# A transformer layer's key stage fed without the norm's inverse deviation

## The edit

The input of the key stage is no longer divided by the deviation. With d the deviation of a token, the stage before gets (x - mean)/d * a + b. Now it gets (x - mean) * a + b * d, which is d times that, and 1/d is applied to what comes out. `inverse` is 1/d as a tile. It goes on the rotation tables (all rotated keys), on the latent, on small, on the values vc, vs, vw as VectorE takes them out of their banks, on `us` and on `res`; a copy of the tables' own columns is kept without it for the queries. The latent that feeds the norm of its own for DSA's keys, kv_lone, is read from the bank.

The order changes too. The four query pairs stand ahead of kc; kw, vs and vw move back; the compressor's product stands ahead of vs; the turns of the values go behind the first scores; logit 2 has one gate pair ahead of it, not two; index logits use banks 3 and 1. The slots of `MORE_RAW` come in at other units.

```diff
+    names += [(n, i) for i in range(4) for n in ("qb", "qa")]
+    names += [("kv", "kc")] + [("gm", 1, i, s) for i in range(2) for s in range(2)]
+    names += [("kv", "vc")] + [("gm", 1, i, s) for i in range(2, 4) for s in range(2)]
+    names += [("kv", "kw")] + [("gm", 0, i, s) for i in range(2) for s in range(2)]
+    names += [("w1", t, i) for i in range(4) for t in range(2)]
+    names += [("kv", "vs")] + [("gm", 0, i, s) for i in range(2, 4) for s in range(2)] + [("kv", "vw")]
...
-    "xa": (U[("kv", "small")] + RAW + 4, 4),
+    "xa": (U[("kv", "small")] + RAW + 7, 4),
     "inputs": (U[("kv", "vw")] + RAW + 8, 10),
-    "sources": (U[("w1", 0, 0)] + RAW + 17, 4),
-    "tmp": (U[("br", 1, 0, 0)] + RAW + 21, 4),
-    "merged": (U[("mo", 0, 0)] + RAW + 25, 1),
+    "sources": (U[("kv", "vw")] + RAW + 18, 4),
+    "tmp": (U[("kv", "vw")] + RAW + 26, 4),
+    "merged": (U[("kv", "vw")] + RAW + 46, 1),
...
# GpSimd
+            pool.wait_ge(rope_loaded, 16)
+            nc.gpsimd.tensor_copy(cs_own[:, :, :], cs_tab[:, :, OWN]).then_inc(consts_ready, 1)
...
-            pool.wait_ge(t_ready, DC)
-            residual(0, xa[:, :, OWN])
             pool.wait_ge(u_ready, 2 * DC)
             tt(us[:, :, :], u_hi[:, :, OWN].bitcast(F32), u_lo[:, :, OWN].bitcast(F32), ALU.add).then_inc(us_ready, 1)
+            pool.wait_ge(us_ready, 1)
+            pool.wait_ge(inverse_ready, 1)
+            by_inverse = inverse[:, OWN].unsqueeze(1).to_broadcast([P, DC, T])
+            tt(us[:, :, :], us[:, :, :], by_inverse, ALU.mult).then_inc(us_ready, 1)
+            residual(0, xa[:, :, OWN])
...
             compress_input(0)
+            compress_input(1)
+            unit_lo(U[("kv", "vs")])
             unit_lo(U[("kv", "vw")])
-            compress_input(1)
...
# TensorE, from ks to the values' turns
             kv_unit("ks")
-            pe.wait_ge(us_ready, 1)
+            pe.wait_ge(us_ready, 2)
             for i in range(2):
-                own_unit(U[("qi", i)], bank[2], us, i, DC, NI * HD)
-            pe.wait_ge(kv_evac, KV_NTH["small"])
-            kv_unit("kc")
+                own_unit(U[("qi", i)], bank[7], us, i, DC, NI * HD)
+            query_pair(0)
...
+            for i in range(1, 4):
+                query_pair(i)
+            pe.wait_ge(kv_evac, KV_NTH["small"])
+            kv_unit("kc")
...
                     if h == 2:
                         gate_pair(1, 0)
-                        gate_pair(1, 1)
                     pe.wait_ge(relu_done, h - 1)
...
+            gate_pair(1, 1)
+            pe.wait_ge(kv_evac, KV_NTH["ks"])
+            kv_unit("vc")
             gate_pair(1, 2)
             gate_pair(1, 3)
+            pe.wait_ge(kv_evac, KV_NTH["kc"])
+            kv_unit("kw")
...
             gate_pair(0, 3)
+            pe.wait_ge(kv_evac, KV_NTH["kw"])
+            kv_unit("vw")
...
+                if i == 0:
+                    turn_values(0)
+                    turn_values(1)
...
# ScalarE, inputs(1, 2) and the key stage
-                        act.wait_ge(t_ready, k + 1)
+                        act.wait_ge(*((centred, k + 1) if k < POOL_CHUNKS else (centred_here, k + 1 - POOL_CHUNKS)))
...
+                    if p:
+                        copy(tmp_u[k % 4][:, :], xa[:, k, :], scale).then_inc(ub_ready, 1)
...
+            act.wait_ge(units_done, U[("qi", 1)] + 1)
+            copy(strip[0][:, :NI * HD], bank[7][:, :NI * HD]).then_inc(strip_ready, 1)
             kv_copy("ks")
...
+            hi_until(U[("kv", "vc")])
+            kv_copy("kc")
+            hi_until(U[("kv", "kw")])
...
# VectorE
+            centre(POOL_CHUNKS)
+            centre(POOL_CHUNKS + 1)
+            dve.wait_ge(std_ready, 1)
             for k in range(DC):
-                tt(xa[:, k, :], xa[:, k, :], tmp[3][:, :], ALU.mult).then_inc(t_ready, 1)
+                dve.wait_ge(ub_ready, DC + k + 1)
+                nc.vector.scalar_tensor_tensor(out=tmp_u[k % 4][:, :], in0=tmp[3][:, :], scalar=aff[:, 1, k:k + 1], in1=tmp_u[k % 4][:, :],
+                                               op0=ALU.mult, op1=ALU.add).then_inc(shifted, 1)
+                if k:
+                    input_lo(1, k - 1)
+                if k < 2:
+                    centre(POOL_CHUNKS + 2 + k)
+                if k == DC - 2:
                     ahead(U[("out", 2, DC - 1)])
+            input_lo(1, DC - 1)
+            nc.vector.reciprocal(inverse[:, OWN], tmp[3][:, OWN]).then_inc(inverse_ready, 1)
+            nc.vector.reciprocal(inverse[:, :S - T], tmp[3][:, :S - T]).then_inc(inverse_ready, 1)
+            dve.wait_ge(inverse_ready, 2)
+            dve.wait_ge(units_done, U[("kv", "lat")] + 1)
+            tt(kvl[:, :], bank[1][:, :], inverse[:, :], ALU.mult).then_inc(keys_scaled, 1)
...
+            tt(cs_tab[:, :, :], cs_tab[:, :, :], inverse[:, :].unsqueeze(1).to_broadcast([P, 2, S]), ALU.mult).then_inc(keys_scaled, 1)
...
+            def value_rows(name, to):
+                dve.wait_ge(units_done, U[("kv", name)] + 1)
+                tt(to[:, :], bank[KV_BANK[name]][:, :], inverse[:, :], ALU.mult).then_inc(v_evac, 1)
+
+            while rounds[0] < 3:
+                top_round()
+            value_rows("vc", vc)
+            while rounds[0] < 9:
+                top_round()
+            rotate_key("kw", roped[1][:, :])
             while rounds[0] < 12:
                 top_round()
...
+            value_rows("vs", v_t[0])
+            value_rows("vw", v_t[1])
```

More of the change, by code:

```diff
@@ L293, in decoder_layer @@
             sem(n) for n in ("consts_ready", "row_ready", "c_spread", "c_ready", "ada_done", "mod_ready"))
-        ub_ready, uh_ready, u_ready, t_ready, centred, centred_here = (
-            sem(n) for n in ("ub_ready", "uh_ready", "u_ready", "t_ready", "centred", "centred_here"))
+        ub_ready, uh_ready, u_ready, shifted, centred, centred_here = (
+            sem(n) for n in ("ub_ready", "uh_ready", "u_ready", "shifted", "centred", "centred_here"))
+        inverse_ready, keys_scaled, v_evac = (sem(n) for n in ("inverse_ready", "keys_scaled", "v_evac"))
         silu_done, hmul_done, hh_done, h_ready = (sem(n) for n in ("silu_done", "hmul_done", "hh_done", "h_ready"))
@@ L487, in compress_input @@
                 else:
-                    pool.wait_ge(kv_evac, KV_NTH["vc"])
+                    pool.wait_ge(v_evac, V_NTH["vc"])
                 pool.wait_ge(cmp_zeroed, t + 1)
@@ L694, in _ @@
                             last.then_inc(units_done, 1)
-            pe.wait_ge(kv_evac, KV_NTH["vw"])
-            for n in range(2):
-                for t in range(KT):
-                    last = nc.tensor.transpose(bank[1 - n][:, t * P:(t + 1) * P], v_t[n][:, t * P:(t + 1) * P], ident)
-                last.then_inc(v_turned, 1)
+            pe.wait_ge(v_evac, V_NTH["vc"])
+            kv_unit("vs")
             pe.wait_ge(q_roped, 3)
@@ L718, in _, with turn_values @@
             gate_pair(0, 3)
+            pe.wait_ge(kv_evac, KV_NTH["kw"])
+            kv_unit("vw")
+            def turn_values(n):
+                if n == 0:
+                    pe.wait_ge(v_evac, V_NTH["vs"])
+                else:
+                    pe.wait_ge(v_evac, V_NTH["vw"])
+                    pe.wait_ge(cmp_read, 5)
+                for t in range(KT):
+                    last = nc.tensor.transpose(V_BANK[n][:, t * P:(t + 1) * P], v_t[n][:, t * P:(t + 1) * P], ident)
+                last.then_inc(v_turned, 1)
             def scores(p):
@@ L942, in inputs @@
                         hi(k - 1)
+                    if p and k == DC - 2:
+                        ahead(U[("out", 2, DC - 1)])
                 if p:
@@ L998, in _ @@
             nc.scalar.activation(tmp[3][:, :], tmp[3][:, :], ACT.Sqrt).then_inc(std_ready, 1)
-            ahead(U[("out", 2, DC - 1)])
             inputs(1, 2)
@@ L1009, in _ @@
             act.wait_ge(units_done, U[("kv", "small")] + 1)
-            ahead(U[("kv", "small")])
-            for n in range(2):
-                copy(small2[:, n * T:(n + 1) * T], bank[0][:, OWN])
             copy(tmp[0][:HD, :], bank[0][:HD, :])
             swap(tmp[2], bank[0], HD).then_inc(kv_evac, 1)
-            act.wait_ge(units_done, U[("kv", "lat")] + 1)
-            ahead(U[("kv", "lat")])
-            copy(kvl[:, :], bank[1][:, :])
-            nc.scalar.activation(kvsq[:, :], bank[1][:, :], ACT.Square).then_inc(kv_evac, 1)
+            act.wait_ge(keys_scaled, 1)
+            nc.scalar.activation(kvsq[:, :], kvl[:, :], ACT.Square).then_inc(kv_evac, 1)
+            ahead(U[("kv", "small")])
             def kv_copy(name):
@@ L1070, in _ @@
             swap(tmp[7], bank[2], P).then_inc(kv_up_read, 1)
-            copy(v_a[:, :, :], bank[6][:, :KT * HD].rearrange("p (t d) -> p t d", t=KT)).then_inc(kv_up_read, 1)
-            kv_copy("vw")
+            copy(v_a[:, :, :], bank[1][:, :KT * HD].rearrange("p (t d) -> p t d", t=KT)).then_inc(kv_up_read, 1)
             act.wait_ge(units_done, U[("w1", 1, 3)] + 1)
```

(10 more changed lines are left out.)

123 lines of the change are left out of this document (50 added, 73 removed).

## What the kernel has to compute

```python
f1 = swiglu(modulate(x, sh1, sc1), ffn1_w_in[l], ffn1_w_out[l])
x = layer_norm(ALPHA * x + 0.5 * g1[:, None, :] * f1, ln1_g[l], ln1_b[l])
h = modulate(x, sh2, sc2) @ w_mix_in[l]
qa, kv_lat, qi, ki, wi, qb, kv6, gb, gm = jnp.split(h, split_points, axis=-1)
ya = dsa_mixer(qa, kv_lat, qi, ki, wi, kv_norm_g[l], w_kv_up[l], pos)
yb = nsa_mixer(qb, kv6, gb, ...)
merged = gate_a * (ya @ w_br_a[l]) + gate_b * (yb @ w_br_b[l])
x = layer_norm(ALPHA * x + g2[:, None, :] * (merged @ w_mix_out[l]), ln2_g[l], ln2_b[l])
f2 = swiglu(modulate(x, sh3, sc3), ffn2_w_in[l], ffn2_w_out[l])
x = layer_norm(ALPHA * x + 0.5 * g3[:, None, :] * f2, ln3_g[l], ln3_b[l])
```

## Where the time went without the edit

| | |
|---|---|
| median of 3 executions | 612.03 us (610.7 to 612.74) |
| profiled execution | 611.5 us; its span on the slowest core 609.5 us |
| spans of the 8 cores | 606.5 to 609.5 us |
| TensorE busy | 570.4 us, 94% |
| VectorE, ScalarE, GpSimd busy | 334.8, 206.9, 35.7 us |
| loads | 142.63 MB, mean 234 GB/s |
| busy tenths of the DMA engines, 40 slices of 15 us | 8999953856675776676679233509688999999991 |

### One profiled run, no edit

The page is one execution under the profiler, slowest core; times in us unless marked ns, Lnnn a source line. Parts: engine busy times, 40 slices in busy tenths (PEclk is TensorE's granted clock), DMA queues, the critical chain, the costliest instruction groups (busy, mean ns, idle before and its releaser), DMA issues.

```text
span 609.5 us, 7048 instructions; the slowest of 8 cores (606.5 to 609.5 us)
## 1 busy us (share of the span) xinstructions
PE 570.4 (94%) x2731; PEld 401.5 (66%) x2731; DVE 334.8 (55%) x530; ACT 206.9 (34%) x319; POOL 35.7 (6%) x42
## 2 busy tenths in 40 slices
PE   4988999999999999999999999589999999899994
PEld 2866788888888888888888878367555546433421
DVE  3666545755566565566557468785659783210002
ACT  3334553122232332212322233466344474331200
POOL 0000000000000000000000000324560000000000
PEclk9999999999999999999999999879999999999999
DMA  8999953856675776676679233509688999999991
GB/s 251 276 288 335 331 197 116 268 183 227 213 215 195 241 239 207 184 233 201 213 220 299 93 110 114 166 3 305 203 277 279 324 334 322 328 330 324 324 326 69
DMA packets 40069, 142.63 MB, mean 234 GB/s; under 512 B 4578, under 2 KB 4834, under 8 KB 40036
## 3 DMA queue, kind: packets, MB, share of 16 engines
q1 hardware_dynamic: 40036, 142.18, 73.1%
HBM read 141.90 MB, written 0.26 MB: 233 GB/s over the span
## 4 chain that ended last, share of the span: by engine, by line
PE 79%; DMA 8%; DVE 7%; ACT 3%; issue 2%; SPq 0%; DVEq 0%; ACTq 0%
PE bank L524 19%; PE bank L525 18%; PE bank L526 18%; PE bank L547 14%; DMA raw<-stream 5%; DMA xa<-x_t 2%; DVE ada L1228 1%; ACT w_hi L901 1%; PE bank L691 1%; DMA ada<-w_ada_t 1%; PE bank L782 1%; PE bank L762 1%; PE bank L819 1%; PE bank L558 1%; PE bank L741 1%
## 5 line engine op out<-in xcount | busy, mean ns | idle before, releaser
L1205 DVE TENSOR_TENSOR w_lo<-raw,w_hi 128x1024 fp32r<-128x1024 f32 x71 | 86.8, 1225 | 122.9 <-ACT w_hi L901 122.8
L901 ACT ACTIVATE w_hi<-raw 128x1024 fp32r<-128x1024 f32 x75 | 79.1, 1057 | 188.0 <-PE bank L526 173.5
L524 PE MATMUL bank<-u_hi,w_hi 128*128 128x512 f32 x336 | 131.6, 392 | 0.7 <-ACT tmp L957 0.7
L525 PE MATMUL bank<-u_lo,w_hi 128*128 128x512 f32 x336 | 131.0, 390 | 0.0
L526 PE MATMUL bank<-u_hi,w_lo 128*128 128x512 f32 x336 | 130.9, 390 | 0.0
L1228 DVE SCALAR_TENSOR_TENSOR ada<-ada,c_act 128x1024 f32<-128x1024 f32 x72 | 86.4, 1219 | 8.2 <-ACT c_act L948 7.1
L524 PEld LDWEIGHTS bank<-u_hi,w_hi 128*128 128x128 f32 x336 | 63.1, 188 | 17.6 <-issue 3.6
L526 PEld LDWEIGHTS bank<-u_hi,w_lo 128*128 128x128 f32 x336 | 63.1, 188 | 13.3
L525 PEld LDWEIGHTS bank<-u_lo,w_hi 128*128 128x128 f32 x336 | 63.1, 188 | 12.9
L524 PE MATMUL bank<-h_hi,w_hi 128*128 128x512 f32 x176 | 69.2, 393 | 1.2 <-DVE h_lo L1285 1.1
L525 PE MATMUL bank<-h_lo,w_hi 128*128 128x512 f32 x176 | 68.7, 390 | 0.0
(11 more groups left out here) (266 smaller groups left out, 623.3 us busy)
## 6 DMA issues: line engine op xcount, KB each, us to landing
raw<-stream SPq DMA_DIRECT2D x127, 512.0 KB, 8.9
ada<-w_ada_t SPq DMA_DIRECT2D x72, 512.0 KB, 6.0
raw_inputs<-stream SPq DMA_DIRECT2D x20, 512.0 KB, 18.4
raw_xa<-stream SPq DMA_DIRECT2D x16, 512.0 KB, 14.6
raw_hidden<-stream SPq DMA_DIRECT2D x12, 512.0 KB, 14.0
raw_sources<-stream SPq DMA_DIRECT2D x8, 512.0 KB, 18.5
raw_tmp<-stream SPq DMA_DIRECT2D x8, 512.0 KB, 17.8
xa<-x_t SPq DMA_DIRECT2D x8, 256.0 KB, 12.2
```

The costliest lines, as they stand in the source:

```text
L524: mm(psum[:, :], hi[:, w], x_hi[:, k, :], start=k == 0, stop=False)
L525: mm(psum[:, :], hi[:, w], x_lo[:, k, :], start=False, stop=False)
L901: return nc.scalar.activation(to, of, ACT.Copy, scale=scale)
L1205: tt(lo[:, :], raw[SLOT[u]][:, :], hi[:, :].bitcast(F32), ALU.subtract).then_inc(lo_ready, 1)
```

## Measured

Faster: a run takes 0.85% less time than it did.

The changed kernel takes 606.93 us (median of 4 executions, 606.48 to 607.72), against 612.03 for the kernel before (610.7 to 612.74). The ratio is 0.9915 with a 95% interval of 0.9892 to 0.9939, so it is some 5.1 us or 0.85% faster. In some executions the cores of a die show a lower mean clock than the others and the kernel takes longer (one of 687.99 us for the kernel before), so these are left out here, and the mean spans further down are over the cores with a mean clock of 0.984 or above.

What follows compares the result with a forecast made beforehand. TensorE bounds the kernel, except for the norm's pause and 8.2 us of load waits at the end. TensorE gains 4.6 + 1.0 - 1.8 - 0.5 = 3.3 us; loads ending 8.3 earlier decide: 603.7 us, range 599.5 to 609.0.

Steps and rivals of the forecast that it cites:

- Pause, 4.1 of gain: Norm ahead of the key stage: TensorE's first key product starts at 394.7, not 398.76, 4.1 us earlier.
- The pair's own wait, 0.5: Key products before 407.81: the pair loses a wait of some 0.5 us, as u_lo of the last chunk comes earlier.
- Value turns 1.0 and the wait for the window values 0.5: Around the first scores: transposes of selected and window values move behind them, 1.0 gained; waiting for VectorE's window values costs 0.5.
- Relu wait, 1.8: Ahead of logit 2: with one gate pair there, TensorE newly waits 1.8 us for ScalarE's relu; bounds 0.7 and 2.5.
- Sum at the first scores, 3.3: TensorE's net gain from norm and key stage when the first scores begin: 3.3 us, bounds 1.5 to 5.5.
- Loads 8.3 earlier: End of the stream: loads end at 587.7 instead of 596, as all units through 142 have landed by 507.9.
- the slot of unit 143: Ring's limit behind attention: this unit goes out at 507.9 (509.4 + 1.8 - 3.3), where before it was 509.96.
- The later of two decides: End of the kernel: TensorE alone would end 11.5 us earlier, the stream 8.3; the later, the stream, sets the time.
- the bound by TensorE alone (600.0): Last product bound by TensorE again, through faster loads or a shorter relu wait: gain up to 12, 600.0 us; chance 0.17.
- The slower case: GpSimd holds VectorE, compressor's values come late and TensorE stands at w1; 616 us if v_evac is at 463; chance 0.07.
- the missing head start (608.7): Loads don't go out early, each unit missing at 508 costs 1.6 us; only TensorE's 3.3 arrive: 608.7 us; chance 0.10.
- the sign that I had named: DMA share well under 0.95 in 414 to 472 would show that the loads' head start is missing.

Runs made afterwards that it cites:

- root in PSUM: Changed kernel with the root of the variance written to a PSUM bank and read there by VectorE's fused operations and reciprocals; mean span 599.2 ± 1.0 us.
- light end: Kernel before and changed kernel, each with the last 16 units loading half their bytes; mean spans 600.4 ± 0.8 and 599.7 ± 1.0 us.

## Looking back

### Why the prediction was right, and where it was not

The forecast was 603.7 us, a gain of 8.3; measured were 606.93 and 5.1. The sign and the mechanism hold: a shorter pause, a new wait for the relu, and the rest of the gain from loads that end earlier. TensorE's part (0.8 for 3.3) and the loads' part (4.9 for 8.3) were both forecast too large.

- *Pause, 4.1 of gain: missed.* It is 3.1. One op of VectorE held by GpSimd was the late bound (395.1, a gain of 3.7), and I chose an earlier value. Two fused instructions were held, and 3.1 lies outside the bounds. The experiment with the root in PSUM returns 1.15 us of pause (6.88 to 5.73), and with it the gain would have been 4.2.
- *The pair's own wait, 0.5:* I read the 0.50 of the earlier trace rows as a wait, and it is that product's length; it began 0.54 us behind the one before it, where 0.23 is usual, so on core 4 the wait was 0.3. From the first key product to the index query the gain is 0.3 in the mean, but by core between 1.2 gained and 0.4 lost, as the clock that fell in the norm's pause came back early or late (9.7 us after the last sum on core 0, 12.9 on core 7). The three cores that gained most here had the lower clock afterwards.
- *Value turns 1.0 and the wait for the window values 0.5: right,* the latter 0.42.
- *Relu wait, 1.8: right in place, 1.91.* What was left out stands behind it: 0.5 us more in the second logits, since ScalarE's second relu is late too, and 1.6 us of lower clock on three cores, 0.6 in the mean. On the five cores without it the terms give -1.0 + 1.91 + 0.5 + 0.42 = 1.8, and measured are 2.0.
- *Sum at the first scores, 3.3: missed.* It is 0.8; the bounds (1.5 to 5.5) didn't hold it. No bound counted the clock behind the relu wait, but the five cores without it gained only 1.1, so the pause and the second logits alone put it outside.
- *Loads 8.3 earlier: missed; 4.9 after the last sum.* Of the forecast, 2.1 was the slot of unit 143 and 6.2 the backlog. The slot came 0.2 later: the formula (509.4 + 1.8 less TensorE's gain) is right, but with 0.9 in it instead of 3.3 it gives 510.3, and 510.3 is the mean measured. That is 2.3 of the 3.4 us missed, and behind it are the pause (1.0), the clock (0.6), the second logits (0.5) and the pair (0.2); the relu's wait itself was in the sum. The backlog gave 5.1 of its 6.2, and part of that is luck. The queue moved 31.8 units in 414 to 472 (mean of the cores), not 34.7, for the share was not near 1.0. Of these 2.9 units 0.5 came back in the next 36 us at some 330 GB/s, and 1.5 because unit 143 went out 2.4 us later than forecast, which gave the queue that time to catch up: one miss hid half of another. Which unit's slot makes the second trough I did not test.
- *The later of two decides: right.* Loads still end the wait on seven of eight cores after. And TensorE also frees the slots: 2.5 us more at the first scores brought 2.7 at the end.

Of the rivals, the bound by TensorE alone (600.0) would have been the light end's 204.4, 2.4 us earlier than measured, so some 604.5; the profiled execution shows it on core 1 alone. The Trainium skill, HBM Reference, "Specifications (TRN2)", gives a core some 358 GB/s. The trace's long stretches stay below it (336 GB/s in the 38 us of core 3 above), and only single stretches of 4 us reach it (364 on core 1). The slower case did not come: GpSimd's input of the compressor began at 448.30 and took 6.41, and TensorE stood nowhere near it. For the missing head start (608.7) the sign that I had named did appear, a share of 0.89 and not 0.95, but the head start came all the same, 5.1 of 6.2 us; it was TensorE's 3.3 us that this rival kept and that fell short. The sign was a bad one, as units that are short by 472 can still be made good by 510.

### What to carry to other kernels

Where a kernel streams weights through a ring of slots, a cut in the compute is worth what it does to the release of slots as well; check the DMA share of every 10 us before counting a queue as full. Count a new pause of TensorE with the clock behind it, put ready products into it, or order ScalarE's work so that what TensorE waits for comes first. Where VectorE works beside GpSimd on the critical path, let one of its two tensors come from PSUM.

### What the runs showed of the hardware

- A pause of 1.9 us between dense float32 products lowered the granted clock, to 0.59 in the stretch shown, on 20 of 48 cores. They were those where the products between norm and index query had run fastest (with the changed kernel's norm and order, the query begins at 24.7 to 25.3 us after the last sum on them and at 25.3 to 26.2 on the others). Pauses of 0.8 and 0.2 us lowered it on none of 24 (8 and 16). What decides between cores I did not settle.
- The last transfers of a stream don't end together: shares of 0.06 to 0.11 are one or two of 16 DMA engines, up to 5.1 us behind the mean, and TensorE went on with the last unit only then (596.58 on core 3, the mean engine done at 591.4).
- A pause at the norm has the same length on all eight cores within 0.02 us (6.88; 5.73), so one execution is enough to size it; the ends of the cores differ by 6 us.
